# Strassen's seven products in one more part of the first FFN's down-projection, and pair 0 alone

### Which function is being tuned?

```python
D_MODEL, DEPTH, D_FF = 1024, 2, 2816        # 512 prompt frames + 8 x 16 sample frames = 640 frames, float32
...
def swiglu(h, w_gate, w_up, w_down):
    return (jax.nn.silu(h @ w_gate) * (h @ w_up)) @ w_down
...
def trunk(x, ...):
    for l in range(DEPTH):
        h = rms_norm(x, pre_mix_g[l])
        # l = 0: pooling mixer and spatial gating; l = 1: gated linear attention
        ...
        x = x + rms_norm(y, post_mix_g[l])
        h = rms_norm(x, pre_ffn_g[l])
        x = x + rms_norm(swiglu(h, w_ffn_gate[l], w_ffn_up[l], w_ffn_down[l]), post_ffn_g[l])
```

### What was edited?

Pair 0 becomes a plain part alone, made right behind up 1. Four parts of two pairs, (1, 2), (3, 4), (5, 6) and (7, 8), are made by seven products, where there were three, and the part (9, 10) stays plain. Pair 1's gate and up products are plain as before, so its four blocks lie in SBUF and not in PSUM when they are split. ScalarE takes pair 0's y out of PSUM, which VectorE did for the first part. The second FFN keeps its parts. The diff, cut:

```diff
 PARTS = ((0, 1), (2, 3), (4, 5), (6, 7), (8,), (9, 10))
+FIRST_PARTS = ((0,), (1, 2), (3, 4), (5, 6), (7, 8), (9, 10))
+PARTS_OF = FIRST_PARTS, PARTS
@@
 SLOT = (0, 1, 0, 1, 0, 1, 0, 1, 0, 1, 0)
-BY_SEVEN = (1, 2, 3)
-SPLIT_PAIRS = [p for n in BY_SEVEN for p in PARTS[n]]
-LATE_SILU = [PARTS[n][1] for n in BY_SEVEN]
+BY_SEVEN = (1, 2, 3, 4)
+SPLIT_PAIRS = [p for n in BY_SEVEN for p in FIRST_PARTS[n]]
+LATE_SILU = [FIRST_PARTS[n][1] for n in BY_SEVEN]
 SPLIT_DOWN = [("down", n, i) for n in BY_SEVEN for i in range(2)]
@@
     yield from (("gate", 0), ("up", 0), ("gate", 1), ("up", 1), ("plain", 0), ("gate", 2))
     for n in BY_SEVEN:
-        a, b = PARTS[n]
-        yield from (("up", a), ("gate", b), ("up", b), ("gate", b + 1), ("down", n, 0), ("down", n, 1))
-    yield from (("up", 8), ("gate", 9), ("up", 9), ("plain", 4), ("gate", 10), ("up", 10), ("plain", 5))
+        a, b = FIRST_PARTS[n]
+        if a >= PLAIN:
+            yield from (("up", a), ("gate", b))
+        yield from (("up", b), ("gate", b + 1), ("down", n, 0), ("down", n, 1))
+    yield from (("up", 9), ("gate", 10), ("up", 10), ("plain", 5))
 
 
@@ sums_apart
 
-            _, layer, _, p = SEVENS[u][0:4]
-            return layer == 1 or p <= PARTS[BY_SEVEN[0]][1] and u <= unit_of(0, "up", 3) or u >= unit_of(0, "gate", 9)
+            layer = SEVENS[u][1]
+            return layer == 1 or u <= unit_of(0, "up", 2) or u >= unit_of(0, "gate", 10)
 
@@ VectorE, plain_pair
                 dve.wait_ge(acc_empty, g + 2)
-                dve.tensor_tensor(up[:], up[:], gate[:], ALU.mult).then_inc(hid_done, 1)
+                made = dve.tensor_tensor(up[:], up[:], gate[:], ALU.mult)
+                if layer == 0 and p in SPLIT_PAIRS:
+                    made.then_inc(split_made, 1)
+                    return
+                made.then_inc(hid_done, 1)
@@ VectorE, gate_out
                 quarters(gate, g, n)
+                if (layer, p) == (0, PLAIN):
+                    dve.wait_ge(acc_empty, g)
                 dve.wait_ge(w_used, used(u))
@@ VectorE, hid_split
 
-            def hid_split(p):
+            def hid_blocks(p):
+
+                if p < PLAIN:
+                    blocks_ = quarters_of(up)
+                    return [(0, 1, blocks_[:, 3:4, :]), (1, 3, blocks_[:, 1:3, :])]
+                return [(0, 3, split_bank(p, 0, 3))]
+
+            def hid_split_sums(p):
 
                 q = SPLIT_PAIRS.index(p)
                 i = q % 2
-                b21, b11, b22 = (split_bank(p, j, j + 1) for j in range(3))
+                if p < PLAIN:
+                    dve.wait_ge(w_used, used(down_units(0, 0)[0]))
+                    b21, b11, b22 = (quarters_of(up)[:, j:j + 1, :] for j in (3, 1, 2))
+                else:
+                    b21, b11, b22 = (split_bank(p, j, j + 1) for j in range(3))
                 b12 = quarters_of(up)[:, 0:1, :]
                 t1, t3, t2, t4 = (hid_t_sum[i][:, j:j + 1, :] for j in range(4))
                 dve.wait_ge(split_made, q + 1)
@@ -1797,18 +1820,32 @@
                 dve.tensor_tensor(t2, b22, t1, ALU.subtract).then_inc(hid_sums, 1)
                 dve.wait_ge(hid_sums, 4 * q + 3)
                 dve.tensor_tensor(t4, b21, t2, ALU.subtract).then_inc(hid_sums, 1)
+
+            def hid_split_low(p):
+
+                q = SPLIT_PAIRS.index(p)
+                i = q % 2
                 raw_lo(unit_of(0, "gate", p + 1) + 1, (0, 1))
                 high, low = hid_b[i]
                 dve.wait_ge(hid_b_hi, q + 1)
-                j = 0
-                for l in low:
-                    n = l.shape[1]
-                    last = dve.tensor_tensor(l[:], split_bank(p, j, j + n), f32(high[:, j:j + n, :]), ALU.subtract)
-                    j += n
-                last.then_inc(acc_empty, 1)
+                if p < PLAIN:
+                    for j, end_, src in hid_blocks(p):
+                        dve.tensor_tensor(low[0][:, j:end_, :], src, f32(high[:, j:end_, :]), ALU.subtract)
+                else:
+                    j = 0
+                    for l in low:
+                        n = l.shape[1]
+                        last = dve.tensor_tensor(l[:], split_bank(p, j, j + n), f32(high[:, j:j + n, :]), ALU.subtract)
+                        j += n
+                    last.then_inc(acc_empty, 1)
                 high, low = hid_t[i]
                 dve.wait_ge(hid_t_hi, q + 1)
                 dve.tensor_tensor(low[:], hid_t_sum[i][:], f32(high[:]), ALU.subtract).then_inc(hid_t_lo, 1)
+
+            def hid_split(p):
+
+                hid_split_sums(p)
+                hid_split_low(p)
 
             def down_out_(n, i):
@@ VectorE, ffn
                 plain_pair(0, 0)
                 plain_pair(0, 1)
-                units, g = down_units(0, 0), group_of(0, "plain", 0)
-                ends = [used(u, j) for u in units for j in range(2)]
                 u = unit_of(0, "gate", 2)
                 frames_lo(0, 2, T1, x[:, 0:4, HALF:])
                 frames_lo(0, 3, B22, x[:, 4:8, 0:HALF])
                 frames_sum(0, 2)
-                y_out(ends[0], g, 0, False)
                 frames_lo(0, 4, B21, x[:, 4:8, HALF:])
                 frames_sum(0, 3)
+                raw_lo(u)
                 frames_lo(0, 5, T3, x[:, 0:4, 0:HALF])
-                y_out(ends[1], g + 1, 2, False)
-                raw_lo(u)
+                sums_lo(u)
                 frames_lo(0, 6, T2, x[:, 4:8, 0:HALF])
-                y_out(ends[2], g + 2, 4, False)
-                sums_lo(u)
+                hid_split_sums(1)
                 frames_lo(0, 7, T4, x[:, 4:8, HALF:])
-                y_out(ends[3], g + 3, 6, False)
-                gate_out(0, 2)
+                hid_split_low(1)
+                gate_out(0, 2, split=True)
                 for n in BY_SEVEN:
-                    first, second = PARTS[n]
-                    up_out(0, first)
-                    hid_split(first)
-                    gate_out(0, second, split=True)
+                    first, second = FIRST_PARTS[n]
+                    if first >= PLAIN:
+                        up_out(0, first)
+                        hid_split(first)
+                        gate_out(0, second, split=True)
                     up_out(0, second)
                     hid_split(second)
                     gate_out(0, second + 1, split=True)
                     down_out_(n, 0)
                     down_out_(n, 1)
-                up_out(0, 8)
-                hid_low(0, 8)
-                gate_out(0, 9)
                 up_out(0, 9)
                 hid_low(0, 9)
-                u, g = down_units(0, 4)[0], group_of(0, "plain", 4)
-                ends = [used(u, j) for j in range(4)]
-                y_out(ends[0], g, 0, True)
-                raw_lo(u + 1)
-                y_out(ends[1], g + 1, 2, True)
-                sums_lo(u + 1)
-                y_out(ends[2], g + 2, 4, True)
-                y_out(ends[3], g + 3, 6, True)
                 gate_out(0, 10)
                 up_out(0, 10)
@@ ScalarE, hid_b_high
                 act.wait_ge(hid_sums, 4 * (q + 1))
+                if p < PLAIN:
+                    high, blocks_ = hid_b[q % 2][0], quarters_of(up)
+                    act.activation(high[:, 0:1, :], blocks_[:, 3:4, :], ACT.Copy)
+                    act.activation(high[:, 1:3, :], blocks_[:, 1:3, :], ACT.Copy).then_inc(hid_b_hi, 1)
+                    return
                 act.activation(hid_b[q % 2][0][:], split_bank(p, 0, 3), ACT.Copy).then_inc(hid_b_hi, 1)
@@ ScalarE, plain_pair
                     frames_hi(B11, x[:, 0:4, HALF:])
-                act.wait_ge(hid_done, PLAIN * layer + p + 1)
+                if layer == 0 and p in SPLIT_PAIRS:
+                    return
+                act.wait_ge(hid_done, layer + p + 1)
@@ ScalarE, up_products
                 u, g, n = unit_of(layer, "up", p), group_of(layer, "up", p), product_index(layer, "up", p)
-                if layer == 0 and p - 1 in SPLIT_PAIRS:
+                if layer == 0 and p == PLAIN:
+                    act.wait_ge(hid_t_lo, 1)
+                elif layer == 0 and p - 1 in SPLIT_PAIRS:
@@ ScalarE, ffn
                 plain_pair(0, 0)
                 plain_pair(0, 1)
-                u = unit_of(0, "gate", 2)
-                frames(0)
+                u, down = unit_of(0, "gate", 2), down_units(0, 0)[0]
+
+                def y_copy(j):
+
+                    g = group_of(0, "plain", 0) + j
+                    act.wait_ge(acc_empty, g)
+                    act.wait_ge(w_used, used(down, j))
+                    act.activation(two(y, 2 * j), banks4(g), ACT.Copy).then_inc(acc_empty, 1)
+
+                act.wait_ge(w_used, used(unit_of(0, "up", PLAIN - 1)))
+                act.wait_ge(t_sums, 1)
+                frames_hi(T1, x[:, 0:4, HALF:])
+                frames_hi(B22, x[:, 4:8, 0:HALF])
+                frames_hi(B21, x[:, 4:8, HALF:])
+                y_copy(0)
                 raw(u, 0, 1, 2)
+                act.wait_ge(t_sums, 2)
```

(36 more changed lines are left out.)

### What does the profiler show before the change?

The page is one execution under the profiler, slowest core; times in us unless marked ns, Lnnn a source line. Parts: engine busy times, 40 slices in busy tenths (PEclk is TensorE's granted clock), DMA queues, the critical chain, the costliest instruction groups (busy, mean ns, idle before and its releaser), DMA issues.

```text
span 1323.3 us, 20013 instructions
## 1 busy us (share of the span) xinstructions
PE 1314.4 (99%) x8496; PEld 1247.4 (94%) x8496; DVE 910.6 (69%) x1123; ACT 544.5 (41%) x805; POOL 404.1 (31%) x307
## 2 busy tenths in 40 slices
PE   9999999999999999999999999999999999999998
PEld 8999999999999999999988879999999898989997
DVE  6764688889898886577555656478886555655656
ACT  6213363444444534335534224244534252433434
POOL 1720231344544543133001110041143224324315
PEclk9999999999999999999999999999999999999999
DMA  9222232222213322342441512414222222222223
GB/s 312 73 73 64 64 139 94 72 96 65 95 65 96 96 75 85 108 152 92 130 137 41 190 65 80 175 32 176 65 66 94 87 81 87 65 95 87 73 102 137
DMA packets 89418, 131.82 MB, mean 100 GB/s; under 512 B 3440, under 2 KB 69744, under 8 KB 88560
## 3 DMA queue, kind: packets, MB, share of 16 engines
q1 hardware_dynamic: 83984, 107.59, 24.8%
q0 software_dynamic: 3664, 19.99, 4.4%
q10 hardware_dynamic: 1680, 2.96, 0.6%
HBM read 114.76 MB, written 15.76 MB: 99 GB/s over the span
## 4 chain that ended last, share of the span: by engine, by line
PE 92%; DVE 4%; POOL 1%; DMA 1%; ACT 1%; issue 1%; ACTq 0%; DVEq 0%; POOLq 0%
PE ps L763 33%; PE ps L851 14%; PE ps L754 10%; PE ps L970 6%; PE ps L1084 5%; PE ps L1097 5%; PE ps L1411 4%; PE ps L800 4%; PE ps L916 2%; PE ps L1161 2%; PE ps L899 1%; PE ps L1042 1%; DMA gF<-post_ffn_g 1%; PE ps L1348 1%; PE ps L1381 1%
## 5 line engine op out<-in xcount | busy, mean ns | idle before, releaser
L1487 DVE TENSOR_TENSOR wl<-stage,wh 128x2048 fp32r<-128x2048 f32 x43 | 106.0, 2466 | 66.3 <-ACT wh L2318 33.3
L2933 POOL TENSOR_TENSOR wsum_apart<-stage 128x512 f32<-128x512 f32 x26 | 35.1, 1350 | 344.0 <-DVE wl L1679 194.4
L1668 DVE TENSOR_TENSOR wbl<-stage,wbh 128x512 fp32r<-128x512 f32 x126 | 96.5, 800 | 34.1 <-ACT wbh L2327 33.5
L2309 ACT ACTIVATE wh<-stage 128x2048 fp32r<-128x2048 f32 x37 | 70.5, 1907 | 94.4 <-PE ps L851 45.0
L2327 ACT ACTIVATE wbh<-stage 128x512 fp32r<-128x512 f32 x126 | 73.7, 623 | 62.0 <-PE ps L1084 30.2
L851 PE MATMUL ps<-xh,wh 128*128 128x320 f32 x296 | 92.0, 311 | 0.0
L851 PE MATMUL ps<-xh,wl 128*128 128x320 f32 x296 | 91.5, 309 | 0.0
L851 PE MATMUL ps<-xl,wh 128*128 128x320 f32 x296 | 91.5, 309 | 0.0
L2432 ACT ACTIVATE gate<-ps 128x320 f32<-128x320 f32 x72 | 31.4, 436 | 143.2 <-PE ps L763 86.5
L1679 DVE TENSOR_TENSOR wl<-wsum_apart,wh 128x2048 fp32r<-128x2048 f32 (+1 forms) x29 | 60.9, 2106 | 29.5 <-ACT wh L2337 28.0
L2856 POOL TENSOR_TENSOR small<-small 64x5 f32<-64x5 f32 (+1 forms) x10 | 12.0, 1201 | 191.5 <-DVE small L1504 191.4
(11 more groups left out here) (471 smaller groups left out, 4496.9 us busy)
## 6 DMA issues: line engine op xcount, KB each, us to landing
stage<-w_ffn_gate SPq DMA_DIRECT2D x22, 1024.0 KB, 5.4
stage<-w_ffn_up SPq DMA_DIRECT2D x22, 1024.0 KB, 5.3
stage<-w_ffn_down SPq DMA_DIRECT2D x22, 1024.0 KB, 5.0
stage<-w_in_odd SPq DMA_DIRECT2D x12, 1024.0 KB, 5.4
x_spill<-x POOLq DMA_DIRECT2D x3, 2560.0 KB, 9.9
x<-x_spill SPq DMA_DIRECT2D x3, 2560.0 KB, 10.6
stage<-w_in_even SPq DMA_DIRECT2D x4, 1024.0 KB, 5.4
stage<-w_out_even SPq DMA_DIRECT2D x4, 1024.0 KB, 5.0
```

Source lines behind the costliest of these rows:

```text
L1487: dve.tensor_tensor(wl[:, s].rearrange("p k c -> p (k c)"), stage[:, s, :], f32(wh[:, s].rearrange("p k c -> p (k c)")), ALU.subtract).the ...
L1668: dve.tensor_tensor(of_blocks(vl, u), raw_blocks(u)[j], f32(of_blocks(vh, u)), ALU.subtract)
L2309: act.activation(wsh[:, u % 2, :], flat_stage(u), ACT.Copy).then_inc(w_hi, 1)
```

### How long did it take before?

| | |
|---|---|
| time, median of 3 (lowest to highest) | 1325.93 us (1324.8 to 1328.34) |
| profiled execution: its own time / its span | 1325.17 us / 1323.3 us |
| TensorE clock granted, mean over the span | 1.00 of full speed |
| TensorE matmul busy | 1314.4 us (99%), 8496 matmuls |
| VectorE / ScalarE / GpSimd busy | 910.6 us (69%) / 544.5 us (41%) / 404.1 us (31%) |
| 160 to 219 us (pairs 0 and 1): TensorE / VectorE busy | 58.97 / 49.50 us of 59 |
| 219 to 279 us (plain part of pairs 0 and 1, pair 2): TensorE / VectorE busy | 59.45 / 49.64 us of 60 |
| 279 to 306 us (pair 3): TensorE / VectorE busy | 27.00 / 23.60 us of 27 |

### What did the forecast say?

The prediction took TensorE, busy for 99% of the span, to bound the kernel where the change acts. Its terms, -3.5 + 2.8 - 0.3, summed to -1.0 us, giving 1325.0 us in the range 1322.3 to 1329.0.

### What happened to the run time?

New time over old: 1.0043, so close to no change.

| | before | after |
|---|---|---|
| time, median | 1325.82 us (6 runs, 1324.56 to 1328.68) | 1332.07 us (6 runs, 1331.14 to 1332.67) |
| ratio after / before, 95% interval | | 1.0043 [1.003, 1.0056] |
| profiled execution: its own time / its span | 1325.17 / 1323.3 us | 1331.14 / 1329.3 us |
| matmuls | 8496 | 8472 |

A forecast was written before the change was run, and what follows sets the result against it.

The forecast's parts named there:

- 24 matmuls of 0.147 us less: TensorE, first FFN: 984 matmuls of 320 columns become 960, 3.5 us less, capping the gain at 0.27%.
- wait ahead of gate 2: Pair 0 ends near 233.0 us, gate 2's weights are ready near 234.8; TensorE waits about 1.8 us.
- ScalarE's copy of gate 2's second product comes late: In gate 2, this copy stands behind pair 1's own differences and parts; estimated at 0.6 us.
- wait for up 2's weights: Pair 1's differences and parts on VectorE press into gate 2; estimated at 0.4 us for up 2's weights.
- a wait for a y copy that vanishes: An existing wait on a y copy goes away, 0.3 us less; ScalarE has room for the y copies.
- some 8 us: VectorE work for pair 1's own differences and parts, forecast to press into gate 2; some 8 us.
- The other side: Slower kernel: pair 1's split holds back up 2 and gate 3, 5 us more waits, 1330 us; slower by over 0.3%: 0.11.

### Why was the prediction wrong?

The main cause: GpSimd's weight sums for up 2 and gate 3 (gate 2, up 2 and gate 3 are the three steps behind pair 0's plain part) ran beside VectorE's work for pair 1, and the two held each other up. Eight of VectorE's operations took about 1.07 us longer each, 8.6 us in all. So up 2's weights were ready at 254.0 us, and TensorE waited 6.8 us for them and ran its next product at half clock. With constants written in place of those two sets of sums, VectorE did the same operations by 245.4 us, the wait was gone, and the kernel took 1323.06 us in place of 1332.07.

The terms, as forecast and as measured:

| term | forecast us | measured us |
|---|---|---|
| 24 matmuls of 0.147 us less | -3.5 | -3.5 (8472 in place of 8496) |
| wait ahead of gate 2 | +1.8 | +1.5 |
| ScalarE's copy of gate 2's second product comes late | +0.6 | no wait in the trace |
| wait for up 2's weights | +0.4 | +6.8 |
| TensorE at half clock behind it | not in the sum | +1.6 |
| a wait for a y copy that vanishes | -0.3 | -0.3 |
| sum | -1.0 | +6.1 (spans 1329.3 - 1323.3 = +6.0) |

The agreement of +6.1 and +6.0 is to some tenths of a us only: a wait of 0.3 us of TensorE for ScalarE's copy, in gate 3, vanished too and stands in no row.

- The gain was sized rightly. In the kernel with the constants, only -3.5 + 1.5 - 0.3 = -2.3 us of these terms are left, and it took 1323.06 us beside 1325.54 of the kernel before: -2.5 us.
- So was gate 2: the forecast had its weights ready near 234.8 us by taking VectorE's rows before and striking out what falls away. They were ready at 234.2.
- The step that failed is the 0.4 us of waiting for up 2's weights. The forecast put "some 8 us" of VectorE for pair 1's own differences and parts into gate 2's step and named nothing that would lengthen an operation there. From the start of VectorE's first operation behind gate 2's weights to the end of up 2's weights it was busy for 19.9 us (234.1 to 254.0). The same operations took 11.2 us (234.2 to 245.4) with GpSimd's sums away, less than the 12.35 us of gate 2's 84 matmuls. Pair 1's own four differences and three low parts are 4.3 us of it without the sums and 8.5 us with them. That the forecast's 8 us lie near the second figure is no foresight, as nothing in its text lengthens them; what it counted in the 8 us it does not say. In pairs 2 and 3 six of these seven operations have an input in PSUM. Pair 1's blocks lie in SBUF, so every operation in this stretch reads SBUF twice, and two sets of sums came back to back.
- Half of the 8.6 us came from the second set of sums. With gate 3's sums alone held back until up 2's weights were split, the wait fell from 6.79 to 2.46 us and the time to 1327.13 us.
- The clock was no term of the sum at all. With the idle time filled by 42 matmuls that nothing reads, up 2's first product took 1.85 us in place of 3.35.
- The other side was seen: the prediction's strongest way to a slower kernel was that pair 1's split holds back up 2 and gate 3 by 5 us more, to 1330 us. The place was right for up 2 (no wait appeared ahead of gate 3), the mechanism behind it was not known, and a chance of 0.11 was too little for a chain that the forecast itself had ending 0.4 us too late.

The trace before had the sign. Line 1742 there is an addition of 320 columns whose inputs both lie in SBUF, and its rows range from 0.48 to 1.48 us. A sum of GpSimd begins 0.17 us ahead of the longest in the first FFN; around the short one GpSimd is idle (536.8 to 559.7 us):

```profile
258.13 1.48 DVE L1742 TENSOR_TENSOR gate<-gate 128x320 f32<-128x320 f32 x1
...
545.09 0.48 DVE L1742 TENSOR_TENSOR gate<-gate 128x320 f32<-128x320 f32 x1
```

```profile
257.96 1.30 POOL L2933 TENSOR_TENSOR wsum_apart<-stage 128x512 f32<-128x512 f32 x1 [5.47 <-DVE wl L1679]
```

### What carries over to other kernels?

When work moves into a step that has little slack, cost each operation by its longest row under the neighbours that it will have there, not by its median, and see first whether its inputs lie in SBUF or PSUM and what GpSimd does meanwhile. Here 3.5 us of matmuls were saved and 8.6 us of VectorE were lost to an engine that was itself never late: its sums for up 2 were done 8 us before VectorE took their low part. And where a wait of TensorE is forecast, add what the clock does behind it: 1.5 to 1.6 us here behind waits of 2.5 and 6.8 us, and nothing behind one of 1.5 us.

### What did the hardware show?

- VectorE's operations with two inputs in SBUF and GpSimd's sums held each other up by whole operations. GpSimd's first sum began at 234.34 us, while VectorE ran four operations without a break at their usual lengths (1.48, 0.48, 0.48, 0.48 us). The sum ended at 237.96, after 3.62 us in place of 1.29, so it stood still for some 2.3 us. VectorE's next operation, which began at 236.84 us, took 0.99 us longer than its like, and from there the two engines alternate: each operation with two inputs in SBUF took about 1.0 to 1.1 us more until GpSimd was done, 0.48 to 1.47 us for 320 columns, 1.48 to 2.58 for 1280. It costs a short operation as much as a long one. The Trainium skill has this in "SBUF — State Buffer", section "Who interferes with whom": VectorE instructions with two SBUF inputs contend with GpSimd instructions that read SBUF, and the shared ports are an exclusive lock. The trace agrees, with about 1.07 us for each meeting. The same section says that GpSimd instructions which only write do not contend. The run with constants agrees: beside the first four writes (234.38 to 236.31 us) VectorE's operations with two SBUF inputs kept 1.49 and 0.49 us, and beside the second four (243.67 to 245.60) the low part of up 2's sums took 2.36 us, where it took 2.35 in the changed kernel with GpSimd idle.
- The same differences with one input in PSUM kept 0.48 to 0.49 us while a sum of GpSimd ran (270.15 us after, beside a sum of 269.44 to 270.87).
- TensorE's clock fell to half, 1.2 in place of 2.4 GHz, behind a wait of 2.46 us as well as behind one of 6.79, and the next product took 3.3 us (250.04 to 253.31) and 3.35. Behind the wait of 1.52 us ahead of gate 2 it stayed at 1.00. Shortening the wait from 6.79 to 2.46 us did not give the clock back.
